# A streaming encoder step: the input loaded by column halves around the first weight unit

## The chip, the cores and the metric

The kernel runs on one core of a Trainium2 chip. The metric is the device time of one execution in microseconds (us). The engines are TensorE (PE in the rows), VectorE (DVE), ScalarE (ACT), GpSimd (POOL) and SyncE (SP); SP and POOL issue the transfers that matter here.

## The reference

One inference step of a two-layer encoder, on 256 prompt rows and 64 sample rows at once (320 in all, `T`). Layer 0 is attention, layer 1 an mLSTM; behind each stands a gated feed-forward part with a short convolution. What the change touches is the first step of layer 0:

```
def rmsnorm(x, g):
    xf = x.astype(jnp.float32)
    y = xf * lax.rsqrt(jnp.mean(xf * xf, axis=-1, keepdims=True) + EPS)
    return (y * g.astype(jnp.float32)).astype(x.dtype)
...
h = rmsnorm(x, prm['ln_mix_pre'][i])
...
qa, ka, va, fa, qb, kb, vb = split_cols(h @ w_in, ATT_SIZES)
```

x has 1,024 columns; `w_in` is 1,024 x 2,312. All is float32.

## The kernel before, in words

**Products.** Every weight product is made of three matmuls in float32r: high part times high part, high times low, low times high. A weight unit is 128 output columns of a weight (1,024 x 128, 512 KB). SP loads unit `u` into `raw[u % 4]` (L423; from the fifth on it waits for `lo_ready`), ACT makes the high part `wh` (`hi(u)`, L1181), DVE the low part `wl` = raw - wh (`lo(u)`, L1482), and PE multiplies it by the input's halves `hH` and `hL`, 8 blocks of 128 rows, 24 matmuls a unit (L668 to L670, `block3`). The activations stand transposed, features on partitions and the 320 rows in the free dimension. The whole kernel is 7,347 matmul records, nearly all of this kind.

**The start.** SP issues the input rows in three transfers (`xtok`, L412 to L414, one semaphore `ld_x`), then the weight units. PE runs `WARM` = 16 throwaway matmuls of ones by the identity (L749; each stands as two records), waits for the whole input and turns its 8 column tiles (L733, three transposes a tile, `turn_rows`). Between turns 1 and 2 it waits for the layer's norm rows and turns them (L746); from tile 3 on three throwaway matmuls follow each turn (L760). DVE copies each turned tile from its PSUM bank to `xT` (L1631), ACT makes `hH` = xT times the norm weight (L1231), DVE makes `hL` (`prenorm_lo`, L1486). `hi(0)` stands ahead of ACT's row, `hi(1)` behind hH of tile 3, `hi(2)` behind all eight; `lo(0)` and `lo(1)` stand between DVE's copies.

**The first units.** `ahead` (L683) runs the first two units (`FIRST` = 2) interleaved, block by block as the halves come (L695, L698). Unit 2 follows, with the norm's column sums inside (`stats`, L708), then unit 3, with L724 behind six of its blocks. The norm's factor isn't in hH: products are scaled at the end. So its chain runs beside them: ACT squares xT (L1236), DVE adds six of the tiles (L400), PE sums over partitions (L708), DVE makes the mean square `ms` (L1491), POOL its root `rcol` (L508), DVE three diagonals (`cv`, L1496), PE spreads them over rows (`spread_rms`, L724), DVE copies that to `rstd` (L1501). Only then can DVE read the banks of units 0 to 3 (L1528, L1530), whose banks PE needs again.

**What the orders around it hold.** Each engine runs its list as written. ACT, behind its squares and `hi(3)`: wait for the narrow weights `wnr` (L1241, L1242), four small copies (L1244), one more (L1247), then `hi(4)` to `hi(6)`. DVE, behind the sums: two operations on the narrow weights, three sink copies, `ms`, `lo(4)`, three more sink copies and L1626, the diagonals, `lo(5)`, `rstd`. POOL's list of transfers begins with a wait for weight unit 2 (L511) and holds, in this order, caches, sinks, `petok`, both narrow weights (L520), parameters. Then comes `rcol`.

**Banks.** `group_banks` gives the groups of PE's results banks 0 to 3 in turn, and the upper kinds 4 to 7. `READ` says for each group which semaphore tells that its bank was read; `bank_free` waits for it.

Of the kernel before, what the change touches and what calls it, by code (L numbers as in the profile page):

```python
# [171 lines left out]
def encoder_step(nc, I, O):  # L172
    ctx = ExitStack()
    with ctx:
# [486 lines left out]
        def _(pe):  # L661
# [86 lines left out]
            for i in range(WARM):  # L748
                mmul(bank[7][:, 0:P], ones[:], ident[:], start=True, stop=True)  # L749
            pe.wait_ge(sem("ld_x"), 48)  # L750
            for j in range(KT):
# [3 lines left out]
                if j == 1:  # L755
                    pe.wait_ge(sem("ld_norms0"), 16 * 5)
                    parameters(1)
                if j >= 3:
                    for i in range(3):
                        mmul(bank[7][:, 0:P], ones[:], ident[:], start=True, stop=True)  # L760
# [403 lines left out]
        def _(act):  # L1164
# [61 lines left out]
            def input_attention():  # L1226
                for j in range(KT):
                    act.wait_ge(sem("x_in"), j + 1)
                    if j == 0:
                        act.wait_ge(sem("par_in"), 1)  # L1230
# [768 lines left out]
```

## Time and profile before

| what | value |
|---|---|
| time, median of 3 runs | 1073.91 us (1071.98 to 1074.48) |
| the profiled execution, its time | 1073.67 us |
| its span | 1072.0 us |
| PE busy | 1059.2 us |
| DVE, ACT, POOL busy | 676.0, 538.1, 222.2 us |
| moved from and to HBM | 145.54 and 4.08 MB |

The span runs from the first to the last recorded instruction; the execution's own time has 1.67 us more around it. Engines run beside each other, so only the chain of work that ended last adds up to the span. A wait is put down to what was released last.

### The profile page before, as it was taken

The page shows a single profiled execution, that of the slowest core. Times are in us where ns is not written, and L with a number is a line of the kernel's source. Part 1 is how long each engine was busy: PE and PEld are TensorE (multiplying, and loading weights), DVE is VectorE, ACT ScalarE, POOL GpSimd, SP SyncE. Part 2 cuts the span into 40 slices and gives each one's busy share as a digit, 9 for nine tenths or more (in the row PEclk, how much of TensorE's full clock was granted, in tenths as well). Part 3 has the DMA queues.
Part 4 walks back from the last instruction along what each step waited for, and adds up shares of the span by engine and source line. Part 5 has one row for each costly group of instructions (what it writes and reads, how often), then busy time and mean ns, then how long its engine had stood idle before and what let it go on. Part 6 is the DMA issues. An engine that isn't in the chain of part 4 may idle for free.

```text
span 1072.0 us, 20386 instructions
## 1 busy us (share of the span) xinstructions
PE 1059.2 (99%) x7347; PEld 1044.3 (97%) x7347; DVE 676.0 (63%) x1260; ACT 538.1 (50%) x920; POOL 222.2 (21%) x361
## 2 busy tenths in 40 slices
PE   8999999999999999999999999999999999999998
PEld 8889999999999999999999999999999999999998
DVE  6876557777777753334977665667777777433364
ACT  5565465555555543333756554545554555433353
POOL 5500033222322320002210102222222333100000
PEclk9999999999999999999999999999999999999999
DMA  9723243555555555554555344365555555555442
GB/s 238 189 71 88 88 138 97 167 157 160 152 154 142 153 148 150 157 146 142 135 153 135 99 122 131 84 149 165 163 158 149 150 145 155 149 149 149 147 118 69
DMA packets 281926, 150.39 MB, mean 140 GB/s; under 512 B 5592, under 2 KB 278816, under 8 KB 281872
## 3 DMA queue, kind: packets, MB, share of 16 engines
q1 hardware_dynamic: 279184, 144.20, 47.9%
q0 software_dynamic: 2544, 5.40, 1.8%
q8 instruction: 37, 0.61, 0.3%
q14 instruction: 17, 0.14, 0.0%
q10 hardware_dynamic: 144, 0.05, 0.0%
HBM read 145.54 MB, written 4.08 MB: 140 GB/s over the span
## 4 chain that ended last, share of the span: by engine, by line
PE 94%; DVE 2%; ACT 2%; issue 1%; POOL 0%; DVEq 0%; ACTq 0%; POOLq 0%
PE bank L668 27%; PE bank L669 27%; PE bank L670 27%; PE bank L695 3%; PE bank L698 2%; PE bank L708 1%; PE bank L1039 1%; PE bank L749 1%; DVE wl L1482 1%; PE bank L941 1%; PE bank L724 0%; PE bank L1124 0%; PE bank L1126 0%; PE bank L1125 0%; ACT S_sb L1202 0%
## 5 line engine op out<-in xcount | busy, mean ns | idle before, releaser
L1482 DVE TENSOR_TENSOR wl<-raw,wh 128x1024 fp32r<-128x1024 f32 x270 | 332.3, 1231 | 252.6 <-ACT wh L1181 250.5
L668 PE MATMUL bank<-hH,wh 128*128 128x320 f32 x1280 | 399.5, 312 | 0.3
L670 PE MATMUL bank<-hH,wl 128*128 128x320 f32 x1280 | 395.5, 309 | 0.0
L669 PE MATMUL bank<-hL,wh 128*128 128x320 f32 x1280 | 395.4, 309 | 0.0
L1181 ACT ACTIVATE wh<-raw 128x1024 fp32r<-128x1024 f32 x270 | 284.3, 1055 | 177.9 <-PE bank L670 164.2
L668 PEld LDWEIGHTS bank<-hH,wh 128*128 128x128 f32 x1280 | 240.4, 188 | 1.5 <-issue 0.6
L669 PEld LDWEIGHTS bank<-hL,wh 128*128 128x128 f32 x1280 | 240.5, 188 | 0.2
L670 PEld LDWEIGHTS bank<-hH,wl 128*128 128x128 f32 x1280 | 240.3, 188 | 0.0
L668 PE MATMUL bank<-hidden_hi,wh 128*128 128x320 f32 x720 | 223.5, 310 | 0.5 <-ACT mix L1371 0.5
L670 PE MATMUL bank<-hidden_hi,wl 128*128 128x320 f32 x720 | 222.5, 309 | 0.0
L669 PE MATMUL bank<-hidden_lo,wh 128*128 128x320 f32 x720 | 222.5, 309 | 0.0
L668 PEld LDWEIGHTS bank<-hidden_hi,wh 128*128 128x128 f32 x720 | 135.2, 188 | 0.9 <-ACT mix L1371 0.8
L669 PEld LDWEIGHTS bank<-hidden_lo,wh 128*128 128x128 f32 x720 | 135.2, 188 | 0.0
L670 PEld LDWEIGHTS bank<-hidden_hi,wl 128*128 128x128 f32 x720 | 135.2, 188 | 0.0
L641 POOL TENSOR_TENSOR fb<-cv,us 128x256 f32<-128x256 f32 x64 | 44.2, 691 | 311.1 <-DVE us L1932 189.0
L400 POOL TENSOR_TENSOR sqb<-sqb 128x320 f32<-128x320 f32 x36 | 37.9, 1052 | 226.9 <-ACT sqb L1422 145.9
L1407 ACT ACTIVATE cv<-cv 128x322 f32<-128x322 f32 x64 | 30.4, 474 | 101.0 <-DVE cv L1927 101.0
L1927 DVE SCALAR_TENSOR_TENSOR cv<-gp,PC,cv 128x322 f32<-128x322 f32 x128 | 70.5, 551 | 7.7
L1411 ACT ACTIVATE hidden_hi<-fb 128x320 f32 (+1 forms) x64 | 30.2, 472 | 78.1 <-POOL cs L645 78.1
L645 POOL COPY cs<-gp 128x4 f32 x64 | 61.9, 967 | 0.0
L1936 DVE TENSOR_TENSOR hidden_lo<-fb,hidden_hi 128x320 f32 (+1 forms) x64 | 31.4, 490 | 43.4 <-ACT hidden_hi L1411 43.4
L1404 ACT ACTIVATE cv<-gp,PC 128x322 f32<-128x322 f32 x64 | 42.1, 658 | 23.2 <-DVE gp L1919 22.3
(375 smaller groups left out, 1034.7 us busy)
## 6 DMA issues: line engine op xcount, KB each, us to landing
raw<-in_w_ffn_up SPq DMA_DIRECT2D x128, 512.0 KB, 4.1
raw<-in_w_ffn_down SPq DMA_DIRECT2D x64, 512.0 KB, 4.0
raw<-in_w_rec_in SPq DMA_DIRECT2D x24, 512.0 KB, 3.9
raw<-in_w_att_in SPq DMA_DIRECT2D x18, 512.0 KB, 5.2
raw<-in_w_ple_gate SPq DMA_DIRECT2D x16, 512.0 KB, 4.0
raw<-in_w_att_out SPq DMA_DIRECT2D x8, 512.0 KB, 3.7
raw<-in_w_rec_out SPq DMA_DIRECT2D x8, 512.0 KB, 3.9
raw<-in_w_ple SPq DMA_DIRECT2D x4, 512.0 KB, 3.5
```

The costliest lines, as they stand in the source:

```text
L400: ops.tensor_tensor(sqb[:, base, :], sqb[:, base, :], sqb[:, j, :], ALU.add).then_inc(sem("sq_added"), 1)
L641: g.tensor_tensor(fb[:, s, 0:TP], cv[:, s, 0:TP], us[:, s, 0:TP], ALU.mult)
L645: g.tensor_copy(dst, tail).then_inc(sem(f"f{l}"), 1)
L668: mmul(out, a, rh[:, k, :], start=first, stop=False)
L669: mmul(out, a, rl[:, k, :], start=False, stop=False)
L670: m = mmul(out, b, rh[:, k, :], start=False, stop=last)
L695: mmul(gbank(gi)[:, 0:T], w[:, u % R, k * P:(k + 1) * P], rh[:, k, :], start=w is wh and k == 0, stop=False)
L1181: A(wh[:, u % R, :], raw[:, u % R, :], ACT.Copy).then_inc(hi_ready, 1)
L1404: A(cv[:, s, :], gp[:, s, 2:T + 4], ACT.Identity, scale=PC[:, l, bass.ds(j + 64, 1)], bias=PC[:, l, bass.ds(j + 96, 1)]).then_inc(sem(f"cv ...
L1482: V.tensor_tensor(wl[:, u % R, :], raw[:, u % R, :], wh[:, u % R, :].bitcast(F32), ALU.subtract).then_inc(lo_ready, 1)
L1927: V.scalar_tensor_tensor(out=cv[:, s, :], in0=gp[:, s, tap:tap + T + 2], scalar=PC[:, l, bass.ds(j + 32 * tap, 1)], in1=cv[:, s, :], op0=A ...
L1936: V.tensor_tensor(FL[:, bass.ds(j, 1), :].rearrange("p a t -> p (a t)"), fb[:, s, :], FH[:, bass.ds(j, 1), :].rearrange("p a t -> p (a t)" ...
```

## The change

The input comes in two column halves, each a transfer of the prompt rows and one of the sample rows, with semaphores `ld_x0` and `ld_x1`. The first half goes ahead of weight unit 0, the second behind it. The throwaway matmuls are 9 ahead of turn 0 and 10 behind turn 3; none stand between turns. Turn 4 stands ahead of unit 0, and turns 5, 6 and 7 behind its blocks 0, 1 and 2. Unit 0 runs alone, block by block; units 1 and 2 follow whole, then the column sums, then unit 3. The turned tiles use banks 4 to 7. Even tiles are copied by DVE, odd ones by ACT; `hi(0)` stands behind ACT's copy of tile 1 and `hi(1)` behind that of tile 5. DVE makes hL 0 and 1 ahead of its copy of tile 4.

```diff
-FIRST = 2
-WARM = 16
+WARM = 9
...
+    fixed.update({("x", j): 4 + j % 4 for j in range(KT)})
...
+            READ[gid("x", j)] = (("x_even", "x_odd")[j % 2], j // 2 + 1)
...
-            sp.dma_start(xtok[:, 0, :], I["x_prompt"][0, 0:P]).then_inc(sem("ld_x"), 16)
-            sp.dma_start(xtok[:, 1, :], I["x_prompt"][0, P:TP]).then_inc(sem("ld_x"), 16)
-            sp.dma_start(xtok[0:TS, 2, :], I["x_sample"][0]).then_inc(sem("ld_x"), 16)
+            def load_x(half):
+                landed = sem(f"ld_x{half}")
+                c = slice(half * 512, (half + 1) * 512)
+                sp.dma_start(xtok[:, 0:2, c], I["x_prompt"][0].rearrange("(t p) d -> p t d", p=P)[:, :, c]).then_inc(landed, 16)
+                sp.dma_start(xtok[0:TS, 2, c], I["x_sample"][0][:, c]).then_inc(landed, 16)
...
+                if l == 0:
+                    load_x(0)
                 for i, c in enumerate(cols):
                     load(UNITS[f"in{l}"] + i, col_unit(w_in[0], c))
+                    if (l, i) == (0, 0):
+                        load_x(1)
...
-            pool.wait_ge(sem("x_in"), KT)
+            pool.wait_ge(sem("x_even"), 4)
+            pool.wait_ge(sem("x_odd"), 4)
...
+            throwaway(WARM)
+            turn_input(0)
+            turn_input(1)
+            pe.wait_ge(sem("ld_norms0"), 16 * 5)
+            parameters(1)
+            turn_input(2)
+            turn_input(3)
+            throwaway(10)
...
-                ahead([UNITS["in0"] + i for i in range(FIRST)], [gid("in0", i) for i in range(FIRST)], hH, hL,
-                      *prenorm_waits("mixpre0"))
-                in_unit(0, 2, lambda k: stats("mixpre0") if k == 5 else None)
+                turn_input(4)
+                gi = gid("in0", 0)
+                bank_free(pe, gi)
+                pe.wait_ge(lo_ready, 1)
+                for k in range(KT):
+                    pe.wait_ge(sem("h_hi"), eights("mixpre0", k))
+                    pe.wait_ge(sem("h_lo"), eights("mixpre0", k))
+                    block3(UNITS["in0"], k, gbank(gi)[:, 0:T], hH, hL, k == 0, k == KT - 1, k == KT - 1)
+                    if k < 3:
+                        turn_input(5 + k)
+                in_unit(0, 1)
+                in_unit(0, 2)
+                stats("mixpre0")
```

PE's list at the start, before. `ident` and `ones` are constants, `nrow_54` the norm rows; x5 and the like count instructions:

```order
L749 MATMUL bank7<-ident,ones 128x128 x15
L733 MATMUL bank0<-ident,xtok_51 128x128 [waits ld_x]
L733 MATMUL bank0<-ident,xtok_51 128x128 x2
L733 MATMUL bank1<-ident,xtok_51 128x128 x3
L746 MATMUL bank2<-ident,nrow_54 128x96 [waits ld_norms0]
L733 MATMUL bank3<-ident,xtok_51 128x128 x3
L733 MATMUL bank0<-ident,xtok_51 128x128 [waits x_in]
L733 MATMUL bank0<-ident,xtok_51 128x128 x2
L760 MATMUL bank7<-ident,ones 128x128 x3
L733 MATMUL bank1<-ident,xtok_51 128x128 [waits x_in]
L733 MATMUL bank1<-ident,xtok_51 128x128 x2
```

and with the change, from the turn of tile 0 to block 1 of unit 0:

```order
L742 MATMUL bank4<-ident,xtok_51 128x128 [waits ld_x0]
L742 MATMUL bank4<-ident,xtok_51 128x128 x2
L742 MATMUL bank5<-ident,xtok_51 128x128 x3
L755 MATMUL bank0<-ident,nrow_54 128x96 [waits ld_norms0]
L742 MATMUL bank6<-ident,xtok_51 128x128 x3
L742 MATMUL bank7<-ident,xtok_51 128x128 x3
L759 MATMUL bank3<-ident,ones 128x128 x10
L742 MATMUL bank4<-ident,xtok_51 128x128 [waits x_even,ld_x1]
L742 MATMUL bank4<-ident,xtok_51 128x128 x2
L677 MATMUL bank1<-hH,wh 128x320 [waits h_lo,h_hi,lo_ready]
L678 MATMUL bank1<-hL,wh 128x320
L679 MATMUL bank1<-hH,wl 128x320
```

The turns of tiles 5 to 7 moved in between the blocks of unit 0, and each block waits for its own hH and hL. L742 is the turn, L755 that of the norm rows, L759 the filler, L677 to L679 the block.

ACT's list, before, from its first weight unit to the wait for the narrow weights:

```order
L1181 ACTIVATE wh<-raw 128x1024 [waits raw_landed0]
L1231 ACTIVATE hH<-xT,NC 128x320 [waits par_in,x_in]
L1231 ACTIVATE hH<-xT,NC 128x320 [waits x_in] x3
L1181 ACTIVATE wh<-raw 128x1024 [waits raw_landed1]
L1231 ACTIVATE hH<-xT,NC 128x320 [waits x_in] x4
L1181 ACTIVATE wh<-raw 128x1024 [waits raw_landed2]
L1236 ACTIVATE sqb<-xT 128x320 x4
L1181 ACTIVATE wh<-raw 128x1024 [waits raw_landed3]
L1236 ACTIVATE sqb<-xT 128x320 x4
L1241 ACTIVATE wide0<-wnr_56 128x8x8 [waits const2,ld_narrow]
```

and with the change:

```order
L1256 ACTIVATE xT<-bank5 128x320 [waits bank_done5]
L1206 ACTIVATE wh<-raw 128x1024 [waits raw_landed0]
L1260 ACTIVATE hH<-xT,NC 128x320 [waits x_even,par_in]
L1256 ACTIVATE xT<-bank7 128x320 [waits bank_done7]
L1260 ACTIVATE hH<-xT,NC 128x320 [waits x_odd]
L1260 ACTIVATE hH<-xT,NC 128x320 [waits x_even]
L1260 ACTIVATE hH<-xT,NC 128x320 [waits x_odd]
L1260 ACTIVATE hH<-xT,NC 128x320 [waits x_even]
L1256 ACTIVATE xT<-bank5 128x320 [waits bank_done5]
L1206 ACTIVATE wh<-raw 128x1024 [waits raw_landed1]
L1260 ACTIVATE hH<-xT,NC 128x320 [waits x_odd]
L1256 ACTIVATE xT<-bank7 128x320 [waits bank_done7]
```

Four copies of turned tiles (L1256) stand in ACT's list now. Its wait for the narrow weights (L1241, now L1282) is where it was, and so is what follows it.

DVE's list, before, from the first copy of a tile to the sums:

```order
L1631 COPY xT<-bank0 128x320 [waits bank_done0]
L1631 COPY xT<-bank1 128x320 [waits bank_done1]
L1616 COPY NC<-bank2 128x96 [waits bank_done2]
L1631 COPY xT<-bank3 128x320 [waits bank_done3]
L1631 COPY xT<-bank0 128x320 [waits bank_done0]
L1482 TENSOR_TENSOR wl<-raw,wh 128x1024 [waits hi_ready]
L1631 COPY xT<-bank1 128x320 [waits bank_done1]
L1631 COPY xT<-bank2 128x320 [waits bank_done2]
L1482 TENSOR_TENSOR wl<-raw,wh 128x1024 [waits hi_ready]
L1631 COPY xT<-bank3 128x320 [waits bank_done3]
L1486 SCALAR_TENSOR_TENSOR hL<-xT,NC,hH 128x320 [waits h_hi]
L1631 COPY xT<-bank0 128x320 [waits bank_done0]
L1486 SCALAR_TENSOR_TENSOR hL<-xT,NC,hH 128x320 [waits h_hi] x7
```

and with the change:

```order
L1671 COPY xT<-bank4 128x320 [waits bank_done4]
L1656 COPY NC<-bank0 128x96 [waits bank_done0]
L1671 COPY xT<-bank6 128x320 [waits bank_done6]
L1522 TENSOR_TENSOR wl<-raw,wh 128x1024 [waits hi_ready]
L1526 SCALAR_TENSOR_TENSOR hL<-xT,NC,hH 128x320 [waits h_hi] x2
L1671 COPY xT<-bank4 128x320 [waits bank_done4]
L1526 SCALAR_TENSOR_TENSOR hL<-xT,NC,hH 128x320 [waits h_hi] x2
L1671 COPY xT<-bank6 128x320 [waits bank_done6]
L1526 SCALAR_TENSOR_TENSOR hL<-xT,NC,hH 128x320 [waits h_hi]
L1522 TENSOR_TENSOR wl<-raw,wh 128x1024 [waits hi_ready]
L1526 SCALAR_TENSOR_TENSOR hL<-xT,NC,hH 128x320 [waits h_hi] x3
L1522 TENSOR_TENSOR wl<-raw,wh 128x1024 [waits hi_ready] x2
```

`lo(0)` has moved up by one copy, three hL stand between the copies, and `lo(1)` stands behind five hL.

## Rows read from the trace of the kernel before

**Rows 1.** The page: busy time and share of the span of each engine.

```profile
PE 1059.2 (99%) x7347; PEld 1044.3 (97%) x7347; DVE 676.0 (63%) x1260; ACT 538.1 (50%) x920; POOL 222.2 (21%) x361
```

**Rows 2.** Timeline of PE, start: start us, us, engine, line, operation, tiles, shapes, count [idle].

```profile
2.70 6.61 PE L749 MATMUL bank<-ident,ones 128*128 128x128 f32 x32 [2.70 <-DVE petok L1610]
...
9.80 0.25 PE L746 MATMUL bank<-ident,nrow 96*128 96x96 f32 x1
...
10.61 0.83 PE L760 MATMUL bank<-ident,ones 128*128 128x128 f32 x6
...
15.18 0.39 PE L695 MATMUL bank<-hH,wh 128*128 128x320 f32 x1
```

**Rows 3.** Timeline of SP's queue: issues, same columns.

```profile
1.73 0.58 SPq L414 DMA_DIRECT2D xtok<-in_x_sample  x1
2.35 1.29 SPq L423 DMA_DIRECT2D raw<-in_w_att_in  x2
```

**Rows 4.** Transfers by tile: queue, count, KB each, us from issue to landing.

```profile
xtok<-in_x_sample SPq DMA_DIRECT2D x1, 256.0 KB, 6.3
...
raw<-in_w_att_in SPq DMA_DIRECT2D x1, 512.0 KB, 7.2
```

**Rows 5.** Rate of all transfers, 0 to 50 us, in 40 slices of 1.25 us.

```profile
GB/s 0 113 247 386 294 188 287 293 289 289 292 282 310 58 121 341 316 192 178 257 282 166 19 69 236 343 295 267 236 236 384 334 272 289 97 12 258 150 7 0
```

**Rows 6.** The chain that ended last, 9 to 32 us: start us, us, what.

```profile
25.17 1.50 PE bank L708 x12
...
31.38 0.50 DVE rstd L1501
```

**Rows 7.** Timeline of DVE.

```profile
19.37 2.35 DVE L1482 TENSOR_TENSOR wl<-raw,wh 128x1024 fp32r<-128x1024 f32 x2
21.64 3.47 DVE L400 TENSOR_TENSOR sqb<-sqb 128x320 f32<-128x320 f32 x6
...
27.68 1.23 DVE L1482 TENSOR_TENSOR wl<-raw,wh 128x1024 fp32r<-128x1024 f32 x1 [0.81 <-ACT wh L1181]
...
29.36 0.67 DVE L1496 TENSOR_SCALAR cv<-ident,rcol 128x128 f32<-128x128 f32 x3
29.95 1.22 DVE L1482 TENSOR_TENSOR wl<-raw,wh 128x1024 fp32r<-128x1024 f32 x1
```

**Rows 8.** Timeline of ACT: the narrow weight, hi(4) to hi(6), and a later copy from a bank.

```profile
24.88 0.26 ACT L1241 ACTIVATE wide<-wnr 128x64 fp32r<-128x64 f32 x1 [3.28 <-DMA wnr<-in_w_rec_in]
...
26.60 2.94 ACT L1181 ACTIVATE wh<-raw 128x1024 fp32r<-128x1024 f32 x3
...
59.08 0.44 ACT L1224 ACTIVATE hidden_hi<-bank 128x320 fp32r<-128x320 f32 x1
```

**Rows 9.** Timeline of POOL.

```profile
13.46 0.75 POOL L512 DMA_DIRECT2D kcs<-in_cache_swa_k  x1 [4.40 <-DMA raw<-in_w_att_in]
...
18.69 0.93 POOL L520 DMA_DIRECT2D wnr<-in_w_rec_in  x1
...
26.95 0.89 POOL L508 TENSOR_TENSOR rcol<-ms,cst 128x3 f32<-128x3 f32 x1 [6.29 <-DVE ms L1491]
```

**Rows 10.** The chain, 31 to 50 us, behind rstd.

```profile
37.00 0.50 DVE mix L1530
...
37.54 0.42 PE bank L668
```

**Rows 11.** Queues, 20.5 to 22.5 us: packets, MB, share of 16 engines.

```profile
q0 software_dynamic: 190, 0.44, 109.9%
q1 hardware_dynamic: 44, 0.02, 4.2%
```

**Rows 12.** Timeline of PE: a weight matmul, two rows left out, and L724 behind them.

```profile
30.13 0.31 PE L668 MATMUL bank<-hH,wh 128*128 128x320 f32 x1
...
30.57 0.78 PE L724 MATMUL bank<-cv,ones 128*128 128x128 f32 x6
```

**Rows 13.** One stretch: PE, PEld, DVE, ACT, POOL busy (x), PEclk, DMA share, GB/s.

```profile
158.76:162.17 3.41, 3.41 (x14) 3.41 (x14) 3.34 (x9) 2.85 (x8) 0.00 (x0) 0.50 0.00 0
```

More of the change, by code:

```diff
@@ L342, in encoder_step @@
             READ[gid("cache", i)] = ("cache_read", n + 1)
-        for name, signal, n in (("x", "x_in", 8), ("pe", "pe_f", 4), ("in0", "in_read0", 18),
+        for j in range(KT):
+            READ[gid("x", j)] = (("x_even", "x_odd")[j % 2], j // 2 + 1)
+        for name, signal, n in (("pe", "pe_f", 4), ("in0", "in_read0", 18),
                                 ("narrow0", "narrow_step0", 1), ("vt", "vt_read", 5), ("kt", "kt_read", 5), ("lf", "lf_read", 1),
@@ L746, in parameters, with throwaway, turn_input @@
                 trans(gbank(gi)[:, 0:n], rows[0:n, l, :], ident[0:n, 0:n]).then_inc(done(gi), 1)
[L748 to L751, printed above, removed]
+            def throwaway(n):
+                for i in range(n):
+                    mmul(bank[3][:, 0:P], ones[:], ident[:], start=True, stop=True)
+            def turn_input(j):
+                if j % 4 == 0:
+                    pe.wait_ge(sem(f"ld_x{j // 4}"), 32)
                 gi = gid("x", j)
@@ L754, in _ @@
                 turn_rows(gi, T, lambda t: xtok[:, t, :], j)
[L755 to L760, printed above, removed]
+            throwaway(WARM)
[6 more added lines that the diff above has]
+            throwaway(10)
             def narrow(l):
@@ L1226, in input_attention, with x_odd, x_normed @@
             def input_attention():
[L1227 to L1230, printed above, removed]
-                    A(hH[:, j, :], xT[:, j, :], ACT.Copy, scale=NC[:, 0, 64 + j:65 + j]).then_inc(sem("h_hi"), 1)
-                    if j == 3:
-                        hi(1)
+                def x_odd(j):
+                    gi = gid("x", j)
+                    bank_full(act, gi)
+                    A(xT[:, j, :], gbank(gi)[:, 0:T], ACT.Copy).then_inc(sem("x_odd"), 1)
+                def x_normed(j):
+                    act.wait_ge(sem(("x_even", "x_odd")[j % 2]), j // 2 + 1)
+                    A(hH[:, j, :], xT[:, j, :], ACT.Copy, scale=NC[:, 0, 64 + j:65 + j]).then_inc(sem("h_hi"), 1)
+                x_odd(1)
+                hi(0)
+                act.wait_ge(sem("par_in"), 1)
+                x_normed(0)
+                x_odd(3)
+                for j in range(1, 5):
+                    x_normed(j)
+                x_odd(5)
+                hi(1)
+                x_normed(5)
+                x_odd(7)
+                x_normed(6)
+                x_normed(7)
                 hi(2)
@@ L1626, in sink_rows, with x_even @@
                         V.tensor_scalar(nsink5[:].rearrange("p a b -> p (a b)"), sink5[:].rearrange("p a b -> p (a b)"), -1.0, None, ALU.mult).then_inc(sem("sinks"), 1)
-                def x_in(j):
+                def x_even(j):
                     gi = gid("x", j)
                     bank_full(dve, gi)
-                    V.tensor_copy(xT[:, j, :], gbank(gi)[:, 0:T]).then_inc(sem("x_in"), 1)
-                x_in(0)
-                x_in(1)
+                    V.tensor_copy(xT[:, j, :], gbank(gi)[:, 0:T]).then_inc(sem("x_even"), 1)
+                x_even(0)
                 par_in(1)
-                x_in(2)
-                x_in(3)
+                x_even(2)
                 lo(0)
-                x_in(4)
-                x_in(5)
+                prenorm_lo("mixpre0", 0, 0, 64)
+                prenorm_lo("mixpre0", 0, 1, 64)
+                x_even(4)
+                prenorm_lo("mixpre0", 0, 2, 64)
+                prenorm_lo("mixpre0", 0, 3, 64)
+                x_even(6)
+                prenorm_lo("mixpre0", 0, 4, 64)
                 lo(1)
-                x_in(6)
-                prenorm_lo("mixpre0", 0, 0, 64)
-                x_in(7)
-                for j in range(1, 8):
+                for j in range(5, 8):
                     prenorm_lo("mixpre0", 0, j, 64)
```

1 line of the change is left out of this document (removed).

## The prediction

> **What bounds it now.** I read the page first: TensorE (PE) is busy 99% of the span [rows 1]. So only two things can shorten the kernel: PE's real work beginning earlier, or a wait inside it going. The change touches only the start, so next comes the timeline of PE. The warm-up filler runs from 2.70 to 9.3, though the three input transfers landed by 1.73 + 6.3 = 8.0 [rows 2 to 4]; turns and more filler follow; the first weight matmul stands at 15.18 [rows 2]. From there a weight matmul starts every 0.147 us (three from 30.13 to 30.57) [rows 12]. Third, the chain of waits: after 15 us it runs through VectorE (DVE), hL, wl and the six square sums, into the column sums (L708, 25.17), and then by way of the rms rows (L724, 30.57) into rstd at 31.38 [rows 6, 12]. It looks as if an earlier input would move all of this.
>
> Fourth, and this decides, the other operands of L724. It needs the three diagonals (DVE L1496). They start at 29.36, directly behind lo(4) at 27.68 and the sink copies; lo(4) had waited 0.81 us for ScalarE's (ACT's) hi(4) [rows 7]. hi(4) starts at 26.60, behind seven small operations of which the first, L1241, had waited 3.28 us for the narrow weight to land, at 24.9 [rows 8]. That is GpSimd's (POOL's) transfer, issued at 18.69 [rows 9]. POOL's transfers are issued in one row behind a wait for the third weight unit (13.46) [rows 9]. Nothing of this hangs on the input. The mean square's own branch is earlier: POOL's rcol ends at 27.84 [rows 9], 1.5 us before the diagonals begin.
>
> Last, what follows L724: DVE runs without a wait from rstd at 31.38 to the copy of unit 4 at 37.00, and PE's unit 5 starts at 37.54 when it ends [rows 10]. So rstd sets PE from there on.
>
> **The change, part by part.**
> *Transfers.* The same 1,280 KB of input and the same units, but 640 KB, unit 0, 640 KB. By the rate row 0.66 MB are moved at 4.3 and 1.3 MB at 6.25 [rows 5]; the latter are seen to have landed at 8.0, 1.7 later, so I put the first half at 6.0 or before. The pieces become 2 KB. The trace has none of these on this queue; the nearest are 4 KB (386 GB/s in the fourth slice) and 512 B (about 289 GB/s from the eighth on) [rows 5]. With 16 engines a 4 KB piece takes 170 ns and one of 512 B 28 ns, so a fixed 8 ns and the rest by bytes; 2 KB come to 89 ns, an estimate of 368 GB/s, so 1.31 MB take 0.17 us more. Bounds: -0.2 (order alone) to 3.4 against 4.5 us, +1.1. I take +0.2, since 2 KB is nearer to 4 KB. It moves the third unit, hence POOL's whole row of issues, hence hi(4). One more issue on SP's queue (0.58 [rows 3]) costs nothing: its transfers lie back to back up to 15 us [rows 5].
>
> *Filler and turns.* 9 filler matmuls are 18 records, at 6.45/32 = 0.20 us each about 3.7 us: until 6.4, behind the landing at 6.0 [rows 2]. Turns 0 and 1 run to 7.9; then PE waits for the norm rows, whose landing the trace doesn't give. Their turn runs at 9.80 without a wait now [rows 2], so it is between 7.9 and 9.8; I take 8.5. Turns 2, 3 and ten fillers (20 records at 0.111) end at 11.3, past the second half (9.6, where unit 0 lands now, as many bytes behind: 2.35 + 7.2 [rows 3, 4]).
>
> *ACT and DVE.* Four of eight copies of turned input go from DVE to ACT, where a later copy of that size from a bank took 0.44 [rows 8]: 1.8 us more on ACT. ACT: copy 1 at 8.1, hi(0) 8.5 to 9.5, then hH and odd copies, hi(1) 13.1 to 14.1, hi(2) at 15.9, squares and hi(3) done at 20.7, long before the narrow weight. DVE: wl(0) at 10.7, hL(0) 11.2, wl(1) at 15.4, hL(5) to hL(7) behind it at 15.9 to 16.8, wl(3) at 20.5, then the six sums (3.5 us): 24.0 instead of 25.1 [rows 7].
>
> *PE.* Block 0 of unit 0 starts at 11.6, 3.6 us earlier. But one unit has 24 matmuls, the pair had 48, so it outruns its halves and waits about 1 us for hL(5). Unit 0 ends at 17.2, unit 1 (24 x 0.147 = 3.5) at 20.8, unit 2 at 24.3; the column sums, without their wait now, 1.4 more: 25.7. Six k of unit 3 are 2.6: PE stands before L724 at 28.4 instead of 30.57. That is 2.2 us won, with all x work covered.
>
> *Where it goes.* The diagonals end at 30.03 [rows 7] as before: ms is earlier, but lo(4) is not. L724 waits about 1.7 us in place of none, starts at 29.7 and ends at 30.5. Behind the diagonals DVE still has lo(5), to 31.17 [rows 7]; then rstd, at 31.18 instead of 31.38. **0.2 us of the 2.2 arrive.** A filler or turn more or less counts nothing while this cover of 1.7 us lasts. POOL's wait for both kinds of copies is met at 15, long before POOL comes to it behind rcol.
>
> *Earlier weight loads.* wl(2) is done at 18.0 instead of 20.6, so the load of unit 6 goes out 2.5 us earlier (now behind the first of the pair at 19.37 [rows 7]). At 20.5 to 22.5 POOL's queue has the 16 DMA engines nearly alone: packet time 109.9% against 4.2% for SP's [rows 11]. Now SP's queue is full then. At best nothing is lost (or 0.3 won, if an engine that is late is late for both). At worst both 512 KB units that follow go ahead of the narrow weight: 2 x 1.8 us at 289 GB/s, 3.6. POOL's queue needs nearly all of the engines only in part of that time, and what it still holds by 22.5 runs beside SP's loads already; so I take a value near the lower end, +0.3.
>
> The Trainium skill (DMA: Bandwidth & Descriptors, Queues, rings and completion order) says that each DMA engine takes turns between the queues' rings, a packet each. That speaks against the change: by it the early loads must slow POOL's transfers. If half of each engine went to SP for those 2 us, the narrow weight would be 1 us later, and the sum 1074.7.
>
> **Sum.** -0.2 + 0.2 + 0.3 = +0.3 us on the profiled execution's 1073.67: **1074.0 us**. That execution lay 0.24 below the median of the runs shown, 1073.91, which span 2.5 us. About 0.2% (2.1 us) is what a measurement can tell from no change, so this is no change.
>
> **Rivals.**
> *The gain arrives (faster).* If the narrow weight lands 1.7 us or more earlier, or ACT isn't what holds the diagonals, PE's 2.2 us remain: 1071.5. For it: the chain of waits names only x work before L724, and L724 waited for nothing. Against it: the 3.28 us wait on ACT and the row behind it. 10%.
> *The narrow weight lands much later (slower).* SP's early loads delay POOL's queue by more than they help; each microsecond beyond 0.2 is lost in full, since hi(4), lo(4) and the diagonals follow. It decides above 2.3 us later; with the worst bound, 3.6, the time is 1077.1. For it: the empty stretch of SP's queue is just where that transfer runs. 8%.
> *The clock stays low longer.* PE now idles up to a microsecond before the norm rows. Records 0.20 apart in the filler and 0.11 after it [rows 2] are the two levels, 1.2 and 2.4 GHz. Later it stood at 1.2 GHz for 3.41 us (granted 0.50) [rows 13]; such a stretch costs half of itself, 1.7 us. At the start that is what the cover before L724 holds, so 1074.0 to 1074.5, still no change. 8%. The Trainium skill (TensorE: Matmul & The Clock Gate, What's actually happening) calls the low clock the default, which activity lifts; the rows agree.
> *The change doesn't act,* because half 0 lands only near 8.0: PE's start moves by about 1 us instead of 3.6, the end by nothing: 1073.9. Counted with the forecast.
>
> **Numbers.** The forecast with this last rival holds 74%. The stretch at half clock at 158.8 may be absent or doubled in a run whatever the change (1.7 us either way), so the forecast's own range is 1072.1 to 1075.9. Taking in the gain that arrives and half of the slow case: 1071.4 to 1076.2. Faster 0.11: the first rival and 1 for runs without that stretch. Slower 0.13: the second rival, 2 of the clock's 8 and 3 for the forecast's own upper end. Same is the rest, 0.76.
>
> **What would show it.** Right: the first block at 11 to 12, unit 0's last blocks waiting for hL, L724 waiting 1 to 2.5 us for DVE's diagonals, ACT's wait for the narrow weight still ending near 25, unit 5 within 1 us of 37.5. If that ACT wait ends before 23, or L724 doesn't wait, the step on hi(4) is wrong; if it ends past 27, the slow rival holds. If unit 5 moves by 2 us and the end doesn't, I have missed a wait behind it.

## The result, and the profile after

| | median, us | runs | lowest to highest |
|---|---|---|---|
| kernel before | 1073.76 | 20 | 1071.98 to 1075.44 |
| changed kernel | 1076.14 | 20 | 1074.48 to 1077.83 |

The ratio is 1.0020, 95% interval 1.0012 to 1.0027: 2.1 to 2.4 us slower, at the border of what a measurement can tell from no change. The forecast was 1074.0 us, its range 1071.4 to 1076.2: the time is in the range, 0.06 below its top, and above the 1075.9 that the forecast's own part of the range allowed. So the forecast "no change" barely held, and what has to be explained is about 2 us that it didn't have.

The profiled execution of the changed kernel took 1075.16 us, 1.49 more than that of before; its span is 1073.4. The page's first row, beside [rows 1]:

```profile
PE 1057.2 (98%) x7323; PEld 1041.9 (97%) x7323; DVE 674.5 (63%) x1256; ACT 540.3 (50%) x924; POOL 222.5 (21%) x361
```

PE is busy for 2 us less, with 24 records of filler fewer, and the kernel is longer: PE waits more. Its timeline up to the first weight matmul, beside [rows 2] (start, duration, engine, line, operation, tiles, shapes, count, idle time before):

```profile
2.70 4.13 PE L759 MATMUL bank<-ident,ones 128*128 128x128 f32 x18 [2.70 <-DVE petok L1650]
6.67 0.82 PE L742 MATMUL bank<-ident,xtok 128*128 128x128 f32 x6
7.71 0.30 PE L755 MATMUL bank<-ident,nrow 96*128 96x96 f32 x1 [0.22 <-DMA nrow<-in_state_ffn_conv]
...
11.49 0.38 PE L677 MATMUL bank<-hH,wh 128*128 128x320 f32 x1
```

The turns start at 6.67 and the first weight matmul stands at 11.49 instead of 15.18. That part does what was meant. Now the same timeline where the norm's factor is spread over the rows (L733, L724 before), beside [rows 12]:

```profile
28.31 0.31 PE L679 MATMUL bank<-hH,wl 128*128 128x320 f32 x1
31.43 1.54 PE L733 MATMUL bank<-cv,ones 128*128 128x128 f32 x6 [2.81 <-DVE cv L1536]
...
40.17 0.41 PE L677 MATMUL bank<-hH,wh 128*128 128x320 f32 x1
```

PE gets there at 28.6, 2 us earlier than before (31.43 less the idle 2.81), and waits 2.81 us for DVE's diagonals. It starts the six matmuls 0.86 later than the kernel before did, and they take 1.54 instead of 0.78. Unit 5 (40.17) comes 2.63 later than 37.54 [rows 10]. What the diagonals had waited for is in the chain that ended last (start, us, what), which had no transfer in it between 9 and 32 us before [rows 6]:

```profile
4.56 9.94 DMA raw<-in_w_att_in
14.51 0.29 issue
14.80 0.75 POOL kcs L520
...
20.03 6.57 DMA wnr<-in_w_rec_in
26.62 0.26 ACT wide L1282
...
28.34 1.05 ACT wh L1206
29.41 1.23 DVE wl L1522
...
31.21 0.18 DVE cv L1536
31.43 1.54 PE bank L733 x6
```

Read it backwards: the diagonals stand behind lo(4), which needs hi(4), which stands on ACT behind the narrow weight, which is the ninth transfer of POOL's list, which waits for the third weight unit. That unit landed at 14.5, so POOL's list starts at 14.80, 1.34 later than 13.46 [rows 9]. The narrow weight's way, 20.03 to 26.62, is 6.59 against 6.19 [rows 8, 9]. 1.34 and 0.40 are the 1.74 by which ACT's wait ends later. The rest of unit 5's delay is the clock. Two stretches of the changed kernel, columns as in [rows 13]:

```profile
30.54:37.37 6.83, 5.94 (x24) 5.90 (x25) 6.64 (x16) 1.79 (x2) 6.83 (x14) 0.50 0.88 246
158.76:162.17 3.41, 1.71 (x12) 1.57 (x13) 2.76 (x7) 1.58 (x4) 0.00 (x0) 1.00 0.00 0
```

The granted clock stood at 0.50, 1.2 GHz, for 6.83 us from 30.54 on. PE had been idle since 28.6. Near 158 us, where the kernel before ran at half clock [rows 13], this execution did not, nor anywhere else between 150 and 166 us. That is in the main why only 1.49 of the 2.63 us are there at the end.

So three candidates stood after this look: the third unit's later landing, contention for the narrow weight, and a low clock behind PE's wait.

### The profile page after: what moved, and what is told of

It reads as the page before. It is cut to its first block, busy times and chain, and to the rows that moved or that the text cites. A ratio compares the mean times of both kernels' runs of the same rounds, so it can differ in the third digit from the quotient of the medians.

```text
span 1073.4 us, 20350 instructions
## 1 busy us (share of the span) xinstructions
PE 1057.2 (98%) x7323; PEld 1041.9 (97%) x7323; DVE 674.5 (63%) x1256; ACT 540.3 (50%) x924; POOL 222.5 (21%) x361
## 4 chain that ended last, share of the span: by engine, by line
PE 91%; DMA 3%; ACT 2%; DVE 1%; issue 1%; POOL 1%; SPq 0%; DVEq 0%; ACTq 0%; POOLq 0%
PE bank L677 26%; PE bank L678 26%; PE bank L679 26%; PE bank L704 3%; PE bank L707 2%; DMA raw<-in_w_ffn_up 1%; PE bank L717 1%; DMA raw<-in_w_att_in 1%; PE bank L1064 1%; DMA wnr<-in_w_rec_in 1%; PE bank L966 1%; PE bank L733 1%; ACT wh L1206 0%; PE bank L1149 0%; PE bank L1151 0%
## 5 line engine op out<-in xcount | busy, mean ns | idle before, releaser
L677 PE MATMUL bank<-hH,wh 128*128 128x320 f32 x1296 | 406.5, 314 | 1.1 <-DVE hL L1526 0.9
L679 PE MATMUL bank<-hH,wl 128*128 128x320 f32 x1296 | 401.6, 310 | 0.0
L678 PE MATMUL bank<-hL,wh 128*128 128x320 f32 x1296 | 401.5, 310 | 0.0
L677 PEld LDWEIGHTS bank<-hH,wh 128*128 128x128 f32 x1296 | 244.3, 189 | 2.7 <-ACT hH L1260 1.2
L678 PEld LDWEIGHTS bank<-hL,wh 128*128 128x128 f32 x1296 | 244.4, 189 | 0.2
L679 PEld LDWEIGHTS bank<-hH,wl 128*128 128x128 f32 x1296 | 244.1, 188 | 0.0
L677 PE MATMUL bank<-hidden_hi,wh 128*128 128x320 f32 x720 | 223.6, 311 | 0.5 <-ACT mix L1411 0.5
L679 PE MATMUL bank<-hidden_hi,wl 128*128 128x320 f32 x720 | 222.7, 309 | 0.0
L677 PEld LDWEIGHTS bank<-hidden_hi,wh 128*128 128x128 f32 x720 | 135.2, 188 | 0.9 <-ACT mix L1411 0.8
L679 PEld LDWEIGHTS bank<-hidden_hi,wl 128*128 128x128 f32 x720 | 135.2, 188 | 0.0
```

Source lines behind the costliest of these rows:

```text
L677: mmul(out, a, rh[:, k, :], start=first, stop=False)
L678: mmul(out, a, rl[:, k, :], start=False, stop=False)
L679: m = mmul(out, b, rh[:, k, :], start=False, stop=last)
```

## The experiments

Eleven runs were made: eight new kernels, two of them twice, and the change itself once more. In runs 1 to 4 theory A is the chain just read; later each expectation says what it is. Times given for the kernel before are its median on the same chip. The ratio is not the quotient of the two medians and lies nearer to that of the means in ten of the eleven runs: half of a kernel's executions can have a low stretch of the clock that the others lack, and the median jumps between the two. Where medians and ratio differ, the ratio with its interval is what counts.

**1. The narrow weights first in POOL's list.** The changed kernel, with this moved ahead of the caches:

```diff
             pool.wait_ge(raw_landed[2], 16)
+            for i, nm in enumerate(("w_att_in", "w_rec_in")):
+                c = (1536, 2048)[i]
+                pool.dma_start(wnr[:, i], I[nm][0][:, c:c + 8].rearrange("(k p) c -> p k c", p=P)).then_inc(sem("ld_narrow"), 16)
             pool.dma_start(kcs[:], I["cache_swa_k"][0, 0].rearrange("p h d -> p (h d)")).then_inc(ld_band, 16)
...
-            for i, nm in enumerate(("w_att_in", "w_rec_in")):
-                c = (1536, 2048)[i]
-                pool.dma_start(wnr[:, i], I[nm][0][:, c:c + 8].rearrange("(k p) c -> p k c", p=P)).then_inc(sem("ld_narrow"), 16)
```

> The changed kernel, but POOL issues the two narrow weights (L520 of before) first in its list of transfers, ahead of the caches, sinks and petok. Theory A (the narrow weight's landing, through hi(4), lo(4) and the diagonals, sets L724): it lands near 20, ACT doesn't wait for it beyond 21, L724 starts when PE comes to it, near 28.5, without a wait, unit 5 starts near 35.4, and the time is about 2 us below the kernel before (ratio 0.998), 4.5 us below the change. Theory B (the new order of unit 0, or the copies moved to ACT, costs the 2.4 us elsewhere): the time stays within 1 us of the change, 1075 to 1077, and L724's wait only moves.

Measured: 1070.68 us against 1073.03 before, ratio 0.9986 (0.9977 to 0.9996). Rows of ACT, PE and DVE:

```profile
20.55 0.26 ACT L1282 ACTIVATE wide<-wnr 128x64 fp32r<-128x64 f32 x1
...
28.36 0.79 PE L733 MATMUL bank<-cv,ones 128*128 128x128 f32 x6
...
29.63 0.48 DVE L1541 COPY rstd<-bank 128x320 f32<-128x320 f32 x1
```

L733 waits for nothing, starts at 28.36 and rstd comes 1.75 us before that of the kernel before [rows 6]. PE's 2 us are real; the narrow weight was what held them back. At the end the ratio gives 1.5 us, less than the 2 expected. A further run on another chip (run 11) agrees.

**2. The same edit in the kernel before,** line for line the diff above.

> The kernel before, with the narrow weights issued first by POOL. Theory A: in the kernel before PE itself comes to L724 only at 30.57, so nothing is won but the 0.2 us that rstd waits behind lo(5): ratio 0.9995 to 1.0005, unit 5 at 37.3 to 37.6. Rival: the narrow weight holds the kernel before as well, and 1.5 to 2 us are won (ratio 0.998).

Measured: 1073.28 against 1073.03, ratio 0.9999 (0.9990 to 1.0008). hi(4) moved up from 26.60 [rows 8] to 23.09, and nothing came of it:

```profile
30.44 0.78 PE L724 MATMUL bank<-cv,ones 128*128 128x128 f32 x6
31.25 0.49 DVE L1501 COPY rstd<-bank 128x320 f32<-128x320 f32 x1 [0.78 <-PE bank L724]
```

There DVE waits for PE and PE's own work sets the start. The earlier start and the earlier narrow weight are worth something only together.

**3. Filler in PE's wait.** Twelve throwaway matmuls in the changed kernel, ahead of the wait before L733.

```diff
-                in_unit(0, 3, rms_at("mixpre0", 6))
+                def warm_rms(k):
+                    if k == 6:
+                        for i in range(12):
+                            mmul(bank[7][:, 0:P], ones[:], ident[:], start=True, stop=True)
+                        spread_rms("mixpre0")
+                in_unit(0, 3, warm_rms)
```

> The changed kernel, with 12 throwaway matmuls (24 records, 2.7 us) between the sixth k of unit 3 and L724, in the time in which PE waits for the diagonals. If the low clock from 30.5 to 37.4 is what L724's wait brought on, it doesn't come, L724's six records take 0.8 us in place of 1.54, and unit 5 starts near 39.1 in place of 40.35: 1.2 us less than the change, about 1074.9, still 1.2 above the kernel before. If the clock is the whole loss, 2.4 us less, 1073.8. If the clock has nothing to do with the wait, no change or up to 0.5 us more (the filler's own records).

Measured: 1075.31 against 1073.03, ratio 1.0024 (1.0013 to 1.0034). In the profile it does its part: L733 takes 0.88 and unit 5 starts at 38.97, 1.20 earlier than in the change's:

```profile
28.29 2.84 PE L830 MATMUL bank<-ident,ones 128*128 128x128 f32 x24
31.43 0.88 PE L733 MATMUL bank<-cv,ones 128*128 128x128 f32 x6 [0.29 <-DVE cv L1543]
```

But a stretch of 3.41 us at half clock stood near 160 us in this execution, and at 1075.14 us its time was that of the change's profiled execution. What the wait's low clock costs over many executions was left to run 6.

**4. Whole rows.** The changed kernel with its input loaded as before: three transfers of whole rows, ahead of unit 0.

```diff
-                sp.dma_start(xtok[:, 0:2, c], I["x_prompt"][0].rearrange("(t p) d -> p t d", p=P)[:, :, c]).then_inc(landed, 16)
-                sp.dma_start(xtok[0:TS, 2, c], I["x_sample"][0][:, c]).then_inc(landed, 16)
+                sp.dma_start(xtok[:, 0, :], I["x_prompt"][0, 0:P]).then_inc(landed, 16)
+                sp.dma_start(xtok[:, 1, :], I["x_prompt"][0, P:TP]).then_inc(landed, 16)
+                sp.dma_start(xtok[0:TS, 2, :], I["x_sample"][0]).then_inc(landed, 16)
...
-                    if (l, i) == (0, 0):
-                        load_x(1)
...
-                if j % 4 == 0:
-                    pe.wait_ge(sem(f"ld_x{j // 4}"), 32)
+                if j == 0:
+                    pe.wait_ge(sem("ld_x0"), 48)
```

> The changed kernel's engine lists, but with the input loaded as before: three transfers of whole rows ahead of weight unit 0. Theory A with the x transfers as the cause: the third weight unit lands at 13.2 as before in place of 14.5, POOL begins at 13.5, the narrow weight lands at 25.0 to 25.5, unit 5 at 37.6 to 38.2, time within 0.5 us of the kernel before. If the earlier loads of units 5 and 6 beside POOL's queue are the larger part, the narrow weight still lands after 26 and the time is 1.2 to 2.4 us above.

Measured: 1072.59 against 1073.03, ratio 1.0005 (0.9996 to 1.0014). POOL's list started at 13.14, the narrow weight was read at 25.25, L733 waited 0.76, rstd came at 31.46. With the input's transfers put back, most of the loss is gone; the narrow weight's way from its issue (18.37) is still 6.88 us against 6.19, though. This is what the earlier loads of units 5 and 6 would do, at some 0.7 us; no run moved these loads alone.

**5 and 6. The change once more, and the filler beside it on one chip.**

> The changed kernel itself, unedited, once more, for a second profiled execution and for a comparison on one chip with the three that run with it. Theory A (three causes: input transfers in two pieces around unit 0, POOL's list behind the third unit, a stretch at half clock called up by PE's wait before L724): the third unit lands at 14.5 again, the narrow weight at 26 to 27, L724 waits 2.5 to 3 us and unit 5 starts at 40 to 40.4, if the clock falls there again; ratio 1.002 to 1.003. Theory B (the stretch at half clock behind that wait was chance, as those near 158 us come and go): the granted clock stays at 1.0 between 20 and 50 us in this execution, and unit 5 starts at 38.9 to 39.2.

> The filler before L724's wait once more, now beside the change on the same chip. Theory A (the wait calls up the stretch at half clock, and its cost of some 1.2 us reaches the end): no half clock between 20 and 50 us, and the median of the runs is 0.7 to 1.3 us below that of the change beside it. Theory B (the stretch only comes early: the one near 158 us that it replaces costs 1.7 us, so the filler buys nothing): a stretch of 3.41 us near 160 us, and the median within 0.4 us of the change's.

Measured: the change 1074.64 (ratio 1.0011, 0.9999 to 1.0024), with the filler 1074.26 (1.0009, 0.9992 to 1.0026), before 1073.03. The second profiled execution of the very same kernel differs from the first:

```profile
13.36 0.75 POOL L520 DMA_DIRECT2D kcs<-in_cache_swa_k  x1 [4.30 <-DMA raw<-in_w_att_in]
...
25.55 0.26 ACT L1282 ACTIVATE wide<-wnr 128x64 fp32r<-128x64 f32 x1 [4.97 <-DMA wnr<-in_w_rec_in]
...
30.36 0.88 PE L733 MATMUL bank<-cv,ones 128*128 128x128 f32 x6 [1.75 <-DVE cv L1536]
```

POOL's list starts at 13.36, not 14.80. L733 waits 1.75 and the clock stays high. Theory A had said 14.5 for the third unit and 2.5 to 3 us for L733's wait, and missed both: the later landing is not fixed, it varies by 1.4 us from execution to execution. Theory B's unit 5 (38.9 to 39.2) missed too; it came at 37.91. Of the filler, theory B held: a stretch of 3.41 us at half clock stood near 160 us, and the median is 0.38 below the change's, not 0.7 to 1.3. The intervals of the two ratios overlap nearly whole, so 0.38 can't be told from nothing.

**7. Both halves ahead of unit 0,** in the same 2 KB pieces.

```diff
                     load_x(0)
+                    load_x(1)
...
-                    if (l, i) == (0, 0):
-                        load_x(1)
```

> Both halves of the input ahead of unit 0, in the same 2 KB pieces; all else as the change. Theory A (the order costs: a second switch of the queue from 2 KB to 512 B pieces): the third unit lands at 13.1 to 13.5 instead of 14.5, POOL's list starts at 13.4 to 13.8, the narrow weight lands at 25.2 to 25.8, L724 starts at 30.0 to 30.6, unit 5 at 37.5 to 38.1; first weight matmul near 12.1; 1073 to 1074 us, 1.5 to 2.5 below the change. Theory B (the 2 KB pieces are slow in themselves): the third unit at 14.2 to 14.6, L724 near 31.4, time within 0.5 us of the change.

Measured: 1074.87, ratio 1.0014 (1.0002 to 1.0025). POOL's list started at 14.73 and L732 (here) at 31.68:

```profile
14.73 0.75 POOL L519 DMA_DIRECT2D kcs<-in_cache_swa_k  x1 [5.64 <-DMA raw<-in_w_att_in]
```

Theory A, that the order around unit 0 costs, fell; theory B (the pieces) stands.

**8. Edits 1 and 7 together.**

> Both edits: the narrow weight first in POOL's list, and both halves of the input ahead of unit 0. Theory A (with the narrow weight early, PE's own start is what L724 follows): the narrow weight 1 to 1.2 us earlier than with that edit alone (18.3), which gains nothing; the first weight matmul 0.6 later (12.1 instead of 11.5), so L724 at 28.4 to 29.0, without a wait, unit 5 at 35.8 to 36.4; 1070.7 to 1071.4, ratio 0.998 to 0.9993. Theory B (the third unit's landing still sets the start, through the halves of the weights): unit 5 at 34.6 to 35.2 and 1069.5, about 1 us below the narrow weight alone.

Measured: 1073.85, ratio 1.0003 (0.9992 to 1.0015). L733 waited for nothing, as both said, but started at 29.99; unit 5 at 37.42 fits neither theory.

```profile
13.02 0.38 PE L676 MATMUL bank<-hH,wh 128*128 128x320 f32 x1 [1.38 <-DVE hL L1525]
```

The first weight matmul is 1.6 us later than with edit 1 alone (11.40): unit 0 lands behind 1,280 KB instead of 640, and ACT waits 1.46 us for it, until 10.10, ahead of hi(0). The expectation had 0.6. Unit 5 is 1.64 later (37.42 against 35.78). So the interleaved order is worth 1.6 us as soon as the narrow weight doesn't hold L733, and nothing while it does.

**9. Each half's prompt rows by two transfers** with one piece per partition each, in the change:

```diff
-                sp.dma_start(xtok[:, 0:2, c], I["x_prompt"][0].rearrange("(t p) d -> p t d", p=P)[:, :, c]).then_inc(landed, 16)
+                for t in range(2):
+                    sp.dma_start(xtok[:, t, c], I["x_prompt"][0, t * P:(t + 1) * P, c]).then_inc(landed, 16)
...
-                    pe.wait_ge(sem(f"ld_x{j // 4}"), 32)
+                    pe.wait_ge(sem(f"ld_x{j // 4}"), 48)
```

> The change, but the prompt rows of each half loaded by two transfers with one piece per partition (in place of one with two), so six input transfers in 2 KB pieces and not four. Whole rows (three executions) gave the third unit at 12.8 to 13.2, halves in 2 KB pieces (seven) at 13.1 to 14.5. Theory A (twice as many pieces for the same bytes is what costs): 13.6 to 14.5 again, L724 waiting 2 us or more, 1075 to 1076. Theory B (the form of the transfer, two pieces in a partition, costs): 12.8 to 13.2, the narrow weight at 25.0 to 25.5, unit 5 at 37.6 to 38.0, 1073.5 to 1074.3.

Measured: 1074.71 against 1073.66, ratio 1.0014 (1.0004 to 1.0023). POOL's list at 14.04, L734 (here) behind a wait of 2.80: theory A, though the time is 0.3 us below what it said. The clock fell behind this wait as well:

```profile
32.33:35.74 3.41, 3.36 (x13) 2.74 (x12) 3.38 (x7) 1.06 (x1) 3.41 (x8) 0.50 1.00 258
```

**10. The halves alone, in the kernel before,** both ahead of unit 0 and nothing else changed.

```diff
-            sp.dma_start(xtok[:, 0, :], I["x_prompt"][0, 0:P]).then_inc(sem("ld_x"), 16)
-            sp.dma_start(xtok[:, 1, :], I["x_prompt"][0, P:TP]).then_inc(sem("ld_x"), 16)
-            sp.dma_start(xtok[0:TS, 2, :], I["x_sample"][0]).then_inc(sem("ld_x"), 16)
+            for half in range(2):
+                c = slice(half * 512, (half + 1) * 512)
+                sp.dma_start(xtok[:, 0:2, c], I["x_prompt"][0].rearrange("(t p) d -> p t d", p=P)[:, :, c]).then_inc(sem("ld_x"), 16)
+                sp.dma_start(xtok[0:TS, 2, c], I["x_sample"][0][:, c]).then_inc(sem("ld_x"), 16)
...
-            pe.wait_ge(sem("ld_x"), 48)
+            pe.wait_ge(sem("ld_x"), 64)
```

> The kernel before with its input loaded as column halves in 2 KB pieces, both ahead of unit 0, and nothing else changed. Theory A (the pieces cost): the third unit at 13.6 to 14.5 instead of 13.17, POOL's list, the narrow weight (25.3 to 26.3) and hi(4) as much later, unit 5 at 38.0 to 39.0, 1073.8 to 1075, ratio 1.0005 to 1.0015. Theory B (the halves cost only in the changed kernel, where more is in flight): the third unit at 12.9 to 13.3 and 1073 to 1073.5, ratio within 0.0005 of 1.

Measured: 1074.33 against 1073.66, ratio 1.0002 (0.9987 to 1.0017), which tells nothing by itself. POOL's list started at 14.04 instead of 13.46, as theory A said; ACT read the narrow weight at 24.30, which theory A had put at 25.3 or later, and unit 5 came at 37.83, before its 38.0. From issue to read it took 5.04 us, with SP's queue less busy beside it (see *Contention* below). PE itself came to L725 (here) only at 30.85, and rstd waited 0.74 us for it.

**11. Edit 1 again, on another chip.**

> The change with the narrow weight first in POOL's list once more, since it is the version to be kept. Theory A (it takes away both the wait before L724 and what the later third unit costs, whatever the chip): L724 without a wait at 28 to 29, unit 5 at 35.5 to 36.5, 1.5 to 2.5 below the kernel before, ratio 0.9977 to 0.9990. Theory B (the first measurement was favourable): ratio 0.9990 to 1.0.

Measured: 1072.22 against 1073.66, ratio 0.9988 (0.9979 to 0.9997). L733 at 28.63 without a wait, unit 5 at 36.05. By the ratios of runs 1 and 11 edit 1 is 1.5 and 1.3 us faster than the kernel before; the intervals exclude a gain of nothing only narrowly. Executions with the same mean granted clock, 0.998, say more: 1071.73 on average against 1073.39 in run 1, 1072.01 against 1073.98 in run 11, 1.7 and 2.0 us less. That is what unit 5 gains in the two profiles (1.76 and 1.49).

### What they say together

| profiled execution | POOL's list | narrow weight read | L733's (L724's) wait | rstd | unit 5 | time |
|---|---|---|---|---|---|---|
| before | 13.46 | 24.88 | 0 | 31.38 | 37.54 | 1073.67 |
| before, halves (10) | 14.04 | 24.30 | 0 | 31.66 | 37.83 | 1074.08 |
| change | 14.80 | 26.62 | 2.81 | 33.01 | 40.17 | 1075.16 |
| change again (5) | 13.36 | 25.55 | 1.75 | 31.75 | 37.91 | 1073.99 |
| filler (3) | 14.56 | 26.62 | 0.29 | 32.81 | 38.97 | 1075.14 |
| filler again (6) | 14.34 | 26.65 | 0.68 | 32.84 | 38.99 | 1075.11 |
| halves together (7) | 14.73 | 26.86 | 0.78 | 33.07 | 39.22 | 1075.10 |
| row tiles (9) | 14.04 | 26.55 | 2.80 | 32.75 | 39.28 | 1074.13 |
| whole rows (4) | 13.14 | 25.25 | 0.76 | 31.46 | 37.61 | 1072.40 |
| narrow first (1) | 14.56 | 20.55 | 0 | 29.63 | 35.78 | 1071.97 |
| narrow first again (11) | 14.68 | 20.60 | 0 | 29.89 | 36.05 | 1073.70 |
| narrow first, halves together (8) | 13.98 | 21.97 | 0 | 31.26 | 37.42 | 1073.55 |
| before, narrow first (2) | 13.19 | 21.38 | 0 | 31.25 | 37.42 | 1073.61 |

In the last four rows ACT reads the narrow weight when it comes to it, without a wait.

*The end follows unit 5.* Take the executions with one stretch of 3.41 us at half clock near 160 us, as in before. From before to (5), (3), (6), (7), (10), (1), (8) and (2) unit 5 moves by 0.37, 1.43, 1.45, 1.68, 0.29, -1.76, -0.12 and -0.12, the time by 0.32, 1.47, 1.44, 1.43, 0.41, -1.70, -0.12 and -0.06. Nothing behind unit 5 gives or takes much. In (11) the clock stood at half for 6.83 us there, and its time is 0.03 above before where unit 5 is 1.49 earlier. The change, (9) and (4) had no such stretch near 160. Its absence is worth half of 3.41, 1.7 us [rows 13], or 1.3 by (4) and by (9), which end 1.34 and 1.28 us lower than unit 5 says. So from 2.63 at unit 5 the change should have ended 0.9 or 1.3 above before; it ended 1.49 above. These last tenths aren't explained.

*The third unit.* With whole rows POOL's list started at 13.46, 13.19 (run 2) and 13.14: mean 13.26, whichever transfer stands first in the list. With halves in 2 KB pieces it started, in ten executions of seven kernels, between 13.36 and 14.80, mean 14.31. The change's own start-up code (the change and runs 1, 3, 5, 6 and 11) gives a mean of 14.38, 0.92 later than 13.46 and 1.12 later than 13.26. Order (7) and form of the transfer (9) show no difference beyond this spread. The later issue isn't it either: SP issues the third unit at 3.68 in the kernel before, at 4.56 in the change and at 5.37 in (9), which then starts POOL's list earlier than the change does. From 4 to 6 us fewer bytes move, first in the kernel before, then in run 10, then in the change (the last two columns are the busy share of the DMA engines and GB/s):

```profile
4.00:6.00 2.00, 2.00 (x11) 2.00 (x11) 0.00 (x0) 0.34 (x1) 1.58 (x8) 1.00 1.03 355
```

```profile
4.00:6.00 2.00, 2.00 (x13) 2.00 (x13) 0.00 (x0) 0.43 (x1) 1.58 (x8) 1.00 0.85 251
```

```profile
4.00:6.00 2.00, 2.00 (x11) 2.00 (x11) 0.00 (x0) 0.42 (x1) 1.58 (x8) 1.00 0.68 152
```

In the change the engines are busy for a smaller share there, 0.68, and also move less in the time in which they are busy: 152 / 0.68 is 224 GB/s, where the kernel before has 355 / 1.03, 345. But part of it comes back at once. Here are 6 to 8 us and 0 to 12 us, the kernel before first, then the change:

```profile
6.00:8.00 2.00, 2.00 (x12) 2.00 (x11) 0.00 (x0) 0.00 (x0) 1.88 (x5) 1.00 1.13 210
0.00:12.00 12.00, 9.30 (x58) 9.25 (x59) 3.72 (x8) 3.51 (x5) 7.04 (x29) 1.00 0.93 237
```

```profile
6.00:8.00 2.00, 1.78 (x14) 1.54 (x13) 0.49 (x1) 0.44 (x1) 1.88 (x5) 1.00 1.07 356
0.00:12.00 12.00, 8.86 (x57) 8.43 (x58) 4.98 (x9) 4.91 (x8) 7.04 (x29) 1.00 0.85 223
```

By 12 us the change has moved 2.68 MB against 2.84: at the 290 GB/s of that time 0.6 us behind, where the third unit lands 1.34 later. So fewer bytes moved explain about half. Why they are fewer, and what the other half is, stays open.

*Contention.* From POOL's issue of the second narrow weight to ACT's read it took 6.59, 6.97, 6.82 and 7.07 us in the four executions of the change with and without filler, mean 6.86, against 6.19. With whole rows, halves together and row tiles it took 6.88, 6.89 and 7.28; in the kernel before with halves 5.04. The queues between issue and read (packets, MB, share of the engines), in the kernel before and then in the change; q0 is POOL's and q1 SP's:

```profile
q0 software_dynamic: 357, 0.79, 58.2%
q1 hardware_dynamic: 1576, 0.80, 49.7%
```

```profile
q1 hardware_dynamic: 1980, 1.00, 80.9%
q0 software_dynamic: 259, 0.49, 26.1%
```

SP's queue (q1) has 73.8% to 92.5% in the seven executions with 6.59 to 7.28 us, 49.7% in before and 39.8% in run 10. That fits SP's earlier loads slowing POOL's transfers. It is argued from these shares; no run took the loads away.

*The clock.* In the profiles it fell near 30 us in both executions where PE had waited 2.8 us (6.83 us at half clock in one, 3.41 in the other) and in none of the other eleven, where this wait was 1.75 or less; nor in run 7 behind a wait of 2.14 ahead of its first weight matmul. Of 31 runs of the change none had a mean granted clock of 0.999 or more, nor had any of the ten of run 9, where PE waited as long. Of the kernel before 40 of 92 had on the chips of the experiments, and of the filler's 20 runs 8. But edit 1, where PE doesn't wait at L733 at all, had 6 of 11 in run 1 and 1 of 11 in run 11, so such counts also differ between two measurements of one kernel. That the long wait brings the low clock, and that filler avoids it, is likely by the profiles and not proven. In time the filler's gain is not seen (0.38 us in the median, against 1.20 at unit 5 in the one profile).

The stretch near 160 us has a wait beside it too. PE's rows there, in the kernel before and in the change:

```profile
158.57 0.49 PE L695 MATMUL bank<-hH,wh 128*128 128x320 f32 x1 [1.70 <-ACT hH L1185]
```

```profile
161.19 0.41 PE L704 MATMUL bank<-hH,wh 128*128 128x320 f32 x1 [1.70 <-ACT hH L1210]
```

All thirteen profiled executions have this wait of 1.70 us, and one of 0.57 or 0.58 us ahead of it. In nine the clock fell to half for 3.41 us, from a point within 0.6 us of the wait's end on either side; in run 11 it fell ahead of the wait, for 6.83 us; in the change, (9) and (4) it stayed at 1.0. So a wait of 1.70 us can have a low stretch beside it as well, and the same wait has none in other executions.

## Why the prediction was right or wrong

**The mechanism was right; that the verdict held is in part luck.** PE was put before L724 at 28.4 and came at 28.6; the first weight matmul at 11.6, and it was at 11.49. The wait there was put down to DVE's diagonals behind lo(4), hi(4) and the narrow weight. The chain now names exactly these, and run 1 shows it: without that wait 1.75 us arrive at rstd. The remark that only POOL's list ties L724 to the transfers was the step that carried the forecast. That the gain doesn't arrive rests on it. But the measured 2.4 us are eight times the forecast 0.3, two terms and the clock all erred the same way, and the median lies in the range only because half of the slow rival was added to it.

**The term -0.2 held.** In runs 3, 6 and 5 the narrow weight is read 1.74, 1.77 and 0.67 later than before, and rstd comes 1.43, 1.46 and 0.37 later: 0.3 won. Predicted 0.2.

**The term +0.2 for the input's transfers was mis-sized, and is the main error.** It was +0.92 on average, between -0.10 and +1.34, inside its bounds of -0.2 to +1.1 on average, at or above the upper one in four of six executions; against the mean of the three executions with whole rows it is +1.12. The step that failed is "I take +0.2, since 2 KB is nearer to 4 KB". It prices the pieces by a rate put between those of 4 KB and 512 B pieces. What the traces show instead is a stretch from 4 to 6 us that is slower than either, with the engines less busy, and a third unit that lands later still than the bytes say. [rows 5] show a low rate between larger and smaller pieces already (294 and 188 GB/s in the fifth and sixth slice), which the working didn't use.

**The term +0.3 for the earlier loads** measured +0.67 (6.86 against 6.19, which is a single execution). It was taken near the lower end of -0.3 to +3.6, rightly. The Trainium skill (DMA: Bandwidth & Descriptors, Queues, rings and completion order) has the engines take turns between queues, and the prediction worked out 1 us later by that rule. POOL's share agrees with it in direction (58.2% before, 26.1% with the change), and 0.67 lies between the term's 0.3 and that 1.

With the three as measured the sum is -0.3 + 0.92 + 0.67 = +1.3 us, 1075.0, for an execution in which the clock does the same as before.

**The clock rival was right in kind and wrong in place.** It was put at the start, behind PE's wait for the norm rows, at 8% and under 0.5 us. There PE waited 0.22, and the records behind it stand as close as in the kernel before. Its reading of [rows 2] as two clock levels isn't borne out by the granted clock, which reads 1.00 from 2.5 to 12 us in both kernels; only the spacing of the records speaks for it, and no run settles which is right. The low stretch came behind the wait of L724, on the path. The prediction had this wait at 1.7 us and called it "cover"; it didn't ask what an idle PE does to the clock. That, and the third unit's later landing, which made the wait 2.81 us, are what took the change to the top of the range. Of the change's 20 runs the five with a mean granted clock of 0.998 take 1074.96 us on average, all 20 take 1076.02. So about 1.1 us of the result goes with lower clocks than that, the upper end of what the measured 1.6 to 2.4 us leave beside the sum's 1.3.

**Of what would show it:** the last blocks of unit 0 waited for hL (0.92 at 16.00), as said. ACT's wait was to end near 25 and ended at 26.62, past neither of the bounds set (23 and 27). Unit 5 was to be within 1 us of 37.5: 40.17 in the first profile, 37.91 in the second. With one profile the step would have been called wrong by 1.7 us; with two it is seen that an execution's start varies by 1.4.

## What to carry to other kernels

Before an engine's start is pulled forward, follow every operand of the first instruction where paths meet, not only the one that came last. Here an eight-column weight, ninth in another engine's list, decided whether 2 us arrived, and moving it alone or the start alone gave nothing. A wait that seems to cost nothing as "cover" can have a stretch at half clock beside it, and then it does cost: read the granted clock around each wait of TensorE. And a landing time from one profiled execution is one draw: where half a microsecond decides, look at two.
